# A layer of three branches and an FFN: first projection on raw x, low weight halves on GpSimd, one VectorE form

**Profile.** How to read it: one execution, slowest core, us unless ns; L and a number is a source line. 1 busy time by engine, 2 the same in 40 slices (tenths; PEclk the granted TensorE clock), 3 DMA queues, 4 the chain that set the end, 5 groups by cost and what they waited for, 6 DMA issues and landing times.

```text
span 1029.4 us, 19474 instructions
## 1 busy us (share of the span) xinstructions
PE 1002.2 (97%) x7994; PEld 980.2 (95%) x7994; DVE 623.4 (61%) x970; ACT 381.2 (37%) x544; POOL 282.0 (27%) x212
## 2 busy tenths in 40 slices
PE   5999999999999999999999999999999999999996
PEld 5999989989998999989999999999999999999996
DVE  4799879975547788796533335555540036666453
ACT  4322337653631665525222334433321122322210
POOL 3200000000030001452344334444434454444350
PEclk9999989999999999999999999999999999999997
DMA  7423227323322323415272222323223332321222
GB/s 237 147 83 99 65 62 63 66 63 92 89 73 62 104 83 117 171 41 185 82 248 85 83 86 80 93 92 99 64 62 93 100 110 89 99 66 53 76 59 87
DMA packets 42605, 97.96 MB, mean 95 GB/s; under 512 B 14640, under 2 KB 15536, under 8 KB 42544
## 3 DMA queue, kind: packets, MB, share of 16 engines
q1 hardware_dynamic: 42544, 97.10, 31.8%
HBM read 89.15 MB, written 7.93 MB: 94 GB/s over the span
## 4 chain that ended last, share of the span: by engine, by line
PE 86%; DVE 11%; issue 1%; POOL 1%; ACT 1%; DMA 0%; SPq 0%; DVEq 0%
PE accs L382 79%; DVE temps L1480 2%; DVE ca L1417 2%; DVE w_split L330 1%; PE misc L950 1%; PE misc L1112 1%; PE misc L956 1%; DVE part L444 1%; PE misc L1077 1%; PE misc L963 1%; PE misc L1128 1%; POOL w_split L330 1%; PE misc L1117 1%; PE misc L1096 1%; DVE xbc L2078 0%
## 5 line engine op out<-in xcount | busy, mean ns | idle before, releaser
L382 PE MATMUL accs<-h_split,w_split 128*128 128x272 f32 x4992 | 637.1, 289 | 4.6 <-POOL h_split L580 2.9
L382 PEld LDWEIGHTS accs<-h_split,w_split 128*128 128x128 f32 x4992 | 628.9, 189 | 10.2 <-issue 4.4
L330 POOL TENSOR_TENSOR w_split<-w_raw,w_split 128x1024 fp32r<-128x1024 f32 (+2 forms) x112 | 252.6, 2263 | 445.1 <-ACT w_split L325 422.3
L382 PE MATMUL accs<-branch,w_split 128*128 128x272 f32 x2208 | 284.8, 290 | 0.0
L382 PEld LDWEIGHTS accs<-branch,w_split 128*128 128x128 f32 x2208 | 280.2, 189 | 3.0 <-issue 2.8
L325 ACT ACTIVATE w_split<-w_raw 128x1024 fp32r<-128x1024 f32 (+3 forms) x168 | 160.0, 962 | 238.4 <-PE accs L382 238.2
L1417 DVE SCALAR_TENSOR_TENSOR ca<-part,params,ca 128x512 f32<-128x512 f32 x120 | 83.7, 749 | 0.4
L330 DVE TENSOR_TENSOR w_split<-w_raw,w_split 128x1024 fp32r<-128x1024 f32 (+1 forms) x56 | 62.1, 1109 | 29.0 <-ACT w_split L325 28.8
L2066 DVE TENSOR_TENSOR xbc<-accs,xbc 128x544 f32<-128x544 f32 x16 | 11.6, 725 | 95.6 <-PE accs L382 95.6
L2043 DVE TENSOR_TENSOR temps<-temps,mixed 128x512 f32<-128x512 f32 x22 | 40.7, 1850 | 26.5 <-ACT temps L920 26.5
L768 ACT ACTIVATE temps<-accs,params 128x544 f32<-128x544 f32 x24 | 17.2, 715 | 93.1 <-PE accs L382 93.1
(11 more groups left out here) (253 smaller groups left out, 710.8 us busy)
## 6 DMA issues: line engine op xcount, KB each, us to landing
w_raw<-in_ffn_w_up SPq DMA_DIRECT2D x44, 512.0 KB, 3.6
w_raw<-in_w_in_main SPq DMA_DIRECT2D x28, 512.0 KB, 3.6
w_raw<-in_w_gate SPq DMA_DIRECT2D x24, 512.0 KB, 3.7
w_raw<-in_ffn_w_down SPq DMA_DIRECT2D x16, 384.0 KB, 3.0
w_raw<-in_ffn_w_down SPq DMA_DIRECT2D x16, 320.0 KB, 2.9
xbc<-in_x SPq DMA_DIRECT2D x16, 272.0 KB, 5.7
w_raw<-in_w_in_z SPq DMA_DIRECT2D x8, 512.0 KB, 3.5
w_raw<-in_ssm_w_out SPq DMA_DIRECT2D x8, 512.0 KB, 3.6
```

The lines of the kernel that those rows point to most:

```text
L330: e.tensor_tensor(w_split[:, s, 1, 0:n], w_raw[:, s, 0:n], w_split[:, s, 0, 0:n].bitcast(F32), ALU.subtract).then_inc(w_lo[s], 1)
L382: mm = pe.matmul(accs[:, a, half, 0:HALF], w_split[:, s, wp, k * P:(k + 1) * P], rhs(s, k, xp, half), start=(first and k == 0 and n == 0), ...
```

**Old kernel.**

| what | value |
|---|---|
| time, median of 3 runs (lowest, highest) | 1029.4 us (1029.18, 1032.2) |
| profiled execution: its time, its span | 1031.21 us, 1029.4 us |
| mean granted clock of TensorE, of full speed | 0.988 |
| TensorE busy | 1002.2 us (97%) |
| weight load busy | 980.2 us (95%) |
| VectorE busy | 623.4 us (61%) |
| ScalarE busy | 381.2 us (37%) |
| GpSimd busy | 282.0 us (27%) |
| DMA | 97.96 MB, mean 95 GB/s |

**Task.**

```python
def layer(x, ...):
    h = rmsnorm(x, norm1_g)
    proj = h @ w_in
    a1, a2, z, xbc, dt_raw, u, v = jnp.split(proj, [...], axis=-1)
    ga = a1 * jax.nn.sigmoid(a2)
    ca, new_hist_a = causal_dwconv(hist_a, ga, conf_conv_w, conf_conv_b)   # 31 taps
    y_a = jax.nn.silu(layernorm(ca, conf_ln_g, conf_ln_b)) @ conf_w_out
    xbc_c, new_hist_ssm = causal_dwconv(hist_ssm, xbc, ssm_conv_w, ssm_conv_b)
    ...                                                      # Mamba-2 scan: y_b
    u = jax.nn.gelu(u)
    vn = layernorm(jax.nn.gelu(v), gmlp_ln_g, gmlp_ln_b)
    y_c = (u * chunk_spatial(vn, gmlp_w_s, gmlp_b_s)) @ gmlp_w_out
    gates = jax.nn.sigmoid(h @ w_gate + b_gate).reshape(n, t, N_BRANCH, D_MODEL)
    mixed = gates[:, :, 0] * y_a + gates[:, :, 1] * y_b + gates[:, :, 2] * y_c
    x = x + mixed @ w_o
    up = rmsnorm(x, norm2_g) @ ffn_w_up
    ag, av = up[..., :D_FF], up[..., D_FF:]
    agc, new_hist_ffn = causal_dwconv(hist_ffn, ag, ffn_conv_w, ffn_conv_b)
    x = x + (jax.nn.silu(agc) * av) @ ffn_w_down
    return x, ...
```

**Modification.** In phase A TensorE multiplies the weights with x times the norm's gain, split as it lands (`raw_at`, in buffers of `branch`); the factor of each token is applied to the results of both halves of the gate by VectorE, and `h_split` is made during phase A for the later phases. x is loaded with the first weight slot in between. GpSimd makes all low halves of the weights but the first four, which VectorE makes. The low halves of activations, the products and the sums of two operands in SBUF that VectorE made with tensor_tensor are now made with scalar_tensor_tensor and a scalar of 1.0; the last piece of the diff stands for some forty such places. The order of taps is shifted, and some loads are issued at other places.

```diff
-WARM = (24, 2, 3, 8)
+WARM = (12, 2, 3, 8)
 
 STATE_ORDER = (4, 5, 6, 7, 0, 1, 2, 3)
 STATES_Z = 4
-TAPS_A = (7, 7)
+TAPS_A = (0, 2, 4, 6)
+TAPS_A2 = (2, 4, 4, 5)
 TAPS_V = 6
-TAPS_U = (3, 5, 5, 2)
-TAPS_X = (5, 4, 5, 2, 3, 2, 2, 2, 1, 1, 1, 0)
+TAPS_U = (3, 6, 6, 10)
+TAPS_X = (5, 10, 5, 2, 3, 2, 1, 1, 0, 0, 0, 0)
...
-        def split_lo(e, p, i, s):
+        def split_lo(pool, p, i, s):
             n = p.kb[s] * P
-            e.wait_ge(w_hi[s], i + (p.quad0 + 1))
-            e.tensor_tensor(w_split[:, s, 1, 0:n], w_raw[:, s, 0:n], w_split[:, s, 0, 0:n].bitcast(F32),
+            pool.wait_ge(w_hi[s], i + (p.quad0 + 1))
+            pool.tensor_tensor(w_split[:, s, 1, 0:n], w_raw[:, s, 0:n], w_split[:, s, 0, 0:n].bitcast(F32),
                                ALU.subtract).then_inc(w_lo[s], 1)
...
+        def raw_at(k):
+            return k, 16 + k
...
+            def load_slot(s):
+
+                src, j = w_src("A", 0, s)
+                sp.dma_start(w_raw[:, s, 0:ELEM], src[j]).then_inc(w_landed[s], 16)
+            sp.dma_start(params[:, 0:KD], ins["params"][:, 0:KD]).then_inc(sem("gain_landed"), 16)
             for j in range(KD):
                 sp.dma_start(xbc[:, j], ins["x"][:, j]).then_inc(sem(f"x_landed{j}"), 16)
-                if j == 3:
-                    sp.dma_start(consts[:, :, :], ins["consts"]).then_inc(sem("consts_landed"), 16)
-            sp.dma_start(params[:, :], ins["params"]).then_inc(sem("params_landed"), 16)
-            load_quad(sp, ph["A"], 0)
+                if j == 0:
+                    load_slot(0)
+            load_slot(1)
+            sp.dma_start(consts[:, :, :], ins["consts"]).then_inc(sem("consts_landed"), 16)
+            load_slot(2)
+            load_slot(3)
+            sp.dma_start(params[:, KD:], ins["params"][:, KD:]).then_inc(sem("params_landed"), 16)
...
-            pool.memset(eps[:, :], EPS).then_inc(sem("eps_set"), 1)
-            pool.memset(temps[0:64, 5, 0:TOK], 0.0).then_inc(sem("rows_zero"), 1)
-            pool.memset(line_a[:, :, 0:CKW - 1], 0.0).then_inc(sem("zeros_a"), 1)
-            split_lo(pool, ph["A"], 0, 0)
-            split_lo(pool, ph["A"], 0, 1)
-            for j in range(1, KD, 2):
-                pool.wait_ge(sem("n1_hi"), j + 1)
-                hi, lo = h_parts(j)
-                pool.tensor_tensor(lo, norm_block(j), hi.bitcast(F32), ALU.subtract).then_inc(sem("n1_lo_odd"), 1)
-            split_lo(pool, ph["A"], 0, 2)
-            split_lo(pool, ph["A"], 0, 3)
+            pool.memset(eps[:, :], EPS).then_inc(sem("cleared"), 1)
+            pool.memset(T(4, P), 0.0).then_inc(sem("cleared"), 1)
+            pool.memset(temps[0:64, 5, 0:TOK], 0.0).then_inc(sem("cleared"), 1)
+            pool.memset(line_a[:, :, 0:CKW - 1], 0.0).then_inc(sem("cleared"), 1)
+            def splits(*quads):
+
+                for name, i in quads:
+                    for s in range(SLOTS):
+                        split_lo(pool, ph[name], i, s)
+
+            splits(("A", 1), ("VU", 0))
             pool.wait_ge(acc_free[1], 4)
-            pool.memset(temps[:, 0:2, 0:SKW - 1], 0.0).then_inc(sem("zeros_x"), 1)
-
-            for s in range(SLOTS):
-                split_lo(pool, ph["G0"], 0, s)
+            pool.memset(temps[:, 0:2, 0:SKW - 1], 0.0).then_inc(sem("cleared"), 1)
+            splits(("VU", 1), *(("X", i) for i in range(3)))
+            splits(*(("G2", i) for i in range(4)))
+
+            splits(*(("G0", i) for i in range(4)), ("Z", 0))
...
+            def x_hi(j):
+
                 act.wait_ge(sem(f"x_landed{j}"), 16)
-                if j >= 2:
-                    act.wait_ge(sem("n1_added"), max(j - 2, 1))
-                act.activation(T(j % 2), xbc[:, j], ACT.Square).then_inc(sem("n1_sq"), 1)
-            root("n1", D)
+                act.activation(branch[:, raw_at(j)[0]], xbc[:, j], ACT.Copy, scale=param("norm1_g", j))\
+                    .then_inc(sem("x_hi"), 1)
+
+            def x_square(j):
+
+                if j >= 4:
+                    act.wait_ge(sem("n1_added"), max(j - 4, 1))
+                if j == 3:
+                    act.wait_ge(sem("x_lo"), 1)
+                act.activation(square_of(j), xbc[:, j], ACT.Square).then_inc(sem("n1_sq"), 1)
+
+            def stat_copy(name, dst):
+
+                act.wait_ge(sem("rms_spread"), nth(name))
+                act.activation(halves(dst), stat, ACT.Copy).then_inc(sem(name + "_stat"), 1)
+            act.wait_ge(sem("gain_landed"), 16)
+            x_hi(0)
+            x_square(0)
             split_hi(act, ph["A"], 0, 0)
+            for j in range(1, KD):
+                x_hi(j)
             split_hi(act, ph["A"], 0, 1)
-            for j in range(KD):
-                act.wait_ge(sem("n1_f32"), j + 1)
-                act.activation(h_split[:, j, 0], norm_block(j), ACT.Copy).then_inc(sem("n1_hi"), 1)
+            for j in range(1, KD):
+                x_square(j)
             split_hi(act, ph["A"], 0, 2)
             split_hi(act, ph["A"], 0, 3)
+            root("n1", D)
+            act.activation(rms_scratch[:, 0:1], eps[:, 0:1], ACT.Sigmoid)
+            stat_copy("n1", stat_n1)
 
 
             def evac_a(i, s):
                 if s % 2 == 0:
-                    wait(act, acc_free[1], 2 * i + s // 2 - 1)
-                    act.activation(halves(T(s // 2)), acc(0), ACT.Sigmoid).then_inc(acc_free[0], 1)
-            act_phase(act, "A", evac_a, unroll=True)
+                    b = 2 * i + s // 2
+                    act.wait_ge(acc_free[0], b + 1)
+                    act.activation(T(s // 2), T(s // 2), ACT.Sigmoid).then_inc(sem("a_sigmoid"), 1)
+
+            def beside_a(i, s):
+                if s % 2:
+                    for j in norm_after(2 * i + s // 2):
+                        act.wait_ge(sem("n1_f32"), j + 1)
+                        act.activation(h_split[:, j, 0], norm_block(j), ACT.Copy).then_inc(sem("n1_hi"), 1)
+            act_phase(act, "A", evac_a, unroll=True, between=beside_a)
...
-            pe.wait_ge(sem("consts_landed"), 16)
-            keep_warm(WARM[0])
-            pe.wait_ge(sem("n1_added"), KD - 1)
-            token_sum(T(2))
-            keep_warm(WARM[1])
-            spread_rms("n1")
-            keep_warm(WARM[2])
+            def raw_ready(s, k):
+
+                if s == 0:
+                    pe.wait_ge(sem("x_lo"), k + 1)
+                if (s, k) == (1, 5):
+                    pe.wait_ge(sem("consts_landed"), 16)
+                    pe.wait_ge(sem("n1_added"), KD - 1)
+                    token_sum(T(2))
+                if (s, k) == (1, 7):
+                    spread_rms("n1")
+            pe.wait_ge(sem("cleared"), WARM_ZERO)
+            keep_warm(WARM[0], first=True)
             p = ph["A"]
-            pe_quad(pe, p, 0, h_rhs, n1_ready)
-            pe_quad(pe, p, 1, h_rhs)
+            pe_quad(pe, p, 0, branch_rhs(raw_at), raw_ready)
+            pe_quad(pe, p, 1, branch_rhs(raw_at))
...
+            def w_lo_first(s):
+
+                dve.wait_ge(w_hi[s], 1)
+                dve.scalar_tensor_tensor(out=w_split[:, s, 1], in0=w_raw[:, s], scalar=1.0,
+                                         in1=w_split[:, s, 0].bitcast(F32), op0=ALU.mult, op1=ALU.subtract)\
+                    .then_inc(w_lo[s], 1)
+
+            def x_lo(j):
+
+                dve.wait_ge(sem("x_hi"), j + 1)
+                hi, lo_ = parts_of(raw_at)(j)
+                dve.scalar_tensor_tensor(out=lo_, in0=xbc[:, j], scalar=param("norm1_g", j), in1=hi.bitcast(F32),
+                                         op0=ALU.mult, op1=ALU.subtract).then_inc(sem("x_lo"), 1)
+            x_lo(0)
+            w_lo_first(0)
+            for j in range(1, KD):
+                x_lo(j)
+            w_lo_first(1)
             for j in range(1, KD):
                 dve.wait_ge(sem("n1_sq"), j + 1)
                 if j >= 2:
                     dve.wait_ge(sem("n1_added"), j - 1)
-                dve.tensor_tensor(T(2), T(0) if j == 1 else T(2), T(j % 2), ALU.add).then_inc(sem("n1_added"), 1)
-            rstd("n1")
-            dve.wait_ge(sem("params_landed"), 16)
-
-            def scaled(name):
-                return lambda j: dve.scalar_tensor_tensor(out=halves(norm_block(j)), in0=halves(xbc[:, j]),
-                                                          scalar=param(name, j), in1=stat, op0=ALU.mult, op1=ALU.mult)
-            operand("n1", KD, scaled("norm1_g"), norm_block, h_parts)
-
-            dve.wait_ge(sem("small_landed"), 16 * 7)
-            dve.tensor_copy(head_of[:, :], heads_f32[:, :])
-            link(dve.tensor_copy(w_dt_split[:, 0], w_dt[:, :, :]))
-            dve.tensor_tensor(w_dt_split[:, 1], w_dt[:, :, :], w_dt_split[:, 0].bitcast(F32), ALU.subtract)\
-                .then_inc(sem("dt_w"), 1)
-
-            def lo(name, i, s):
-                split_lo(dve, ph[name], i, s)
-
-            order_next = {"A": ("VU", 0), "VU": ("X", 0), "X": ("G2", 0)}
-
-            def lo_ahead(name, i, s):
```

(173 more changed lines are left out.)

77 lines of the change are left out of this document (33 added, 44 removed).

**Forecast.** The prediction took TensorE to bound nearly the whole span; 10 to 11 us from the earlier third block plus 1 to 2 us from VectorE's shorter chain gave 1017 us, range 1011 to 1022.

**Effect.** Slower: a run takes 1.6% more time than it did.

The changed kernel took 1046.72 us (median of 4 runs, 1045.18 to 1047.99) against 1029.29 us for the kernel before on the same chip: a ratio of 1.0161, 95% interval 1.0141 to 1.0181. It is slower by about 17 us. The profiled execution has a span of 1044.2 us.

The account below looks back on a forecast made before the run.

Parts of the forecast that it names:

- The start: First phase: raw x split as it lands; third output block ends at 32 to 33 us instead of 43.3, 10 to 11 us less.
- VectorE loses 56 low halves at 1.11 us: VectorE, spared these low halves, should have a shorter chain at the second phase's statistics, by 1 to 2 us.
- All later phases follow at TensorE's pace: After the first phase: later phases follow TensorE, so the third block's 10 to 11 us carry through.
- VectorE's relief: Second phase's statistics: a chain through VectorE gets 1 to 2 us shorter without the 56 low halves.
- The factors on the results and the 16 operations for the normalised x: First phase, VectorE: 8 factors on results and 16 operations for normalised x, 0.74 us each, 18 us.
- GpSimd's 2.26 us stay hidden: Weight low halves: GpSimd takes 2.26 us for one but has 6.1 us per block, so that stays hidden.
- The strongest way to slower: First phase: late VectorE scaling holds both accumulators and, with slow GpSimd halves, outweighs the start's gain; about 1035 us, slower 0.03.
- The one form: VectorE's two-operand operations written as scalar_tensor_tensor with scalar 1.0: expected to change little on TensorE's path.

**Why the prediction was wrong.**

The forecast was 1017 us, 12 us faster; the kernel takes 1046.72 us. The main cause is that 56 low weight halves moved from VectorE to GpSimd, whose subtractions hold VectorE's operations meanwhile. With that move alone the kernel took 1047.62 us; with the rest of the change and without the move it took 1028.07 us, against 1029.71 us for the kernel before.

**The start, right in kind and nearly in size.** The prediction let the third output block of the first phase end 10 to 11 us earlier, since raw x is split as it lands. It ended about 9 us earlier, near 34.4 instead of 43.37 us.

**"VectorE loses 56 low halves at 1.11 us", the step that failed.** The sum booked the saving and put at nothing what GpSimd's subtraction does to VectorE meanwhile. A tap that starts just after a subtraction can be held until it ends: one lasted 2.88 us beside a subtraction of 2.44 us, ending 0.55 us after it, instead of about 0.75 us. The Trainium skill has this on the page "SBUF — State Buffer", section "SBUF: two separate sides": VectorE operations with two SBUF inputs and GpSimd operations that read SBUF share a pair of ports under "an exclusive lock, not a bandwidth split", held for the whole instruction. The traces agree: that tap took some 2.1 us longer than a free one. Put into numbers, the 120 taps took 116.4 us instead of 83.2 us with the halves on VectorE, and the 36 operations of the short convolution 37.9 instead of 28.9 us: 42 us in these two groups alone. What VectorE was spared up to phase G2 is 33.7 us, the busy time of its low halves in the kernel before. A move to another engine meant to relieve VectorE thus made its work longer, in just the stretch where it had least room. (The figure of 1.11 us is a mean over two sizes, 1.25 us for 128x1024 and 0.68 us for 128x512, and VectorE took over the first four halves from GpSimd; neither changes the account.)

**"All later phases follow at TensorE's pace", which failed with it.** The prediction took the 10 to 11 us of the start as a gain by itself and added 1 to 2 us for VectorE's relief. The runs show that the start is worth little without the relief. With raw x and the low halves still on VectorE, the gain in the end was 1.6 us, with an interval that includes none. From 30 to 220 us VectorE was busy 170.4 of 190 us before; in that kernel it was busy 183.5. The factors on the results and the 16 operations for the normalised x, some 18 us by the prediction's own estimate, had lain partly in the idle start and lie now in this stretch. The products of G2 start at 218.75 us then, against 219.74 us before, though the third block had started at 29.53 us. TensorE's high busy share hid that VectorE was nearly as full. That this work is what eats the gain is argued from these stretches and was not isolated by a run. What is shown is that the start's gain comes through when VectorE has room: with GpSimd filling zeros in place of those low halves, so that VectorE neither made them nor had its taps held, TensorE ran almost without a break from 27.11 us, G2 started at 202.10 us and the kernel took 1013.25 us. That lies inside the range that was forecast, 1011 to 1022 us. So the hold is what parts the forecast from the result, as far as these runs show; the kernel with zeros leaves the low halves out, and its fill is shorter than the subtraction (1.80 against 2.39 us), so it is no exact measure.

**"GpSimd's 2.26 us stay hidden", true of TensorE.** No wait of TensorE's in the changed kernel, down to 0.3 us, is for a low half of GpSimd's. The cost was hidden from the engine that the prediction watched and fell on the other.

**The strongest way to slower** that the prediction named (about 1035 us, chance 0.03) had the right sign and the wrong weight. It named VectorE's scaling work first, and GpSimd's halves as slow rather than as holding VectorE. The scaling stayed in the kernel of 1028.07 us and cost no more than the start's gain. **The one form** of VectorE's two-operand operations was rightly left out: with tensor_tensor in its place the changed kernel took 1047.55 us.

The page of the kernel before had shown the sign. In the FFN, where GpSimd made every low half already, a VectorE multiplication of 128x512 took 1850 ns on average, while a tap of the same size in the phases without GpSimd took 749 ns:

```profile
L1417 DVE SCALAR_TENSOR_TENSOR ca<-part,params,ca 128x512 f32<-128x512 f32 x120 | 83.7, 749 | 0.4
...
L2043 DVE TENSOR_TENSOR temps<-temps,mixed 128x512 f32<-128x512 f32 x22 | 40.7, 1850 | 26.5 <-ACT temps L920 26.5
```

The two differ in form, which the run with tensor_tensor showed not to matter, and in their neighbour on GpSimd.

**What to carry to other kernels.**

Before work moves from VectorE to GpSimd, compare the same VectorE operation in a stretch with GpSimd at work and in one without: if the mean doubles, each moved operation can also cost VectorE up to its length on GpSimd, here some 2.4 us for a slot of 1024 against the 1.2 us that VectorE was spared. By these runs such a move does not pay where VectorE is nearly full with operations on two SBUF tensors; where VectorE has idle time or reads PSUM it may, which no run here tried. And an earlier start is worth only what the fullest engine of the next stretch has left, by that stretch's busy times and not by the average of the span.

**What the runs showed of the hardware that was not expected.**

GpSimd's subtraction holds VectorE's operations on two SBUF tensors, in either form (128x512 in the FFN took on average 1848 ns with tensor_tensor and 1845 ns with the one form, against some 0.7 us free), and not those that read one operand from PSUM, as this timeline of the changed kernel shows:

```profile
694.43 0.85 DVE L2130 TENSOR_TENSOR temps<-accs,temps 128x272 f32<-128x272 f32 x3
696.33 1.14 DVE L2133 SCALAR_TENSOR_TENSOR branch<-temps,branch 128x544 f32 x1 [1.04 <-ACT branch L967]
...
694.48 2.40 POOL L332 TENSOR_TENSOR w_split<-w_raw,w_split 128x1024 fp32r<-128x1024 f32 x1 [0.73 <-ACT w_split L327]
```

The three pieces from the accumulator (L2130) took 0.85 us together beside GpSimd's operation, and no such piece in the whole kernel took more than 0.444 us; the next one on two SBUF tensors (L2133) was held until after its end at 696.88 us.

GpSimd's fill of SBUF held no tap. But it did hold operations with only one SBUF tensor and a scalar (tensor_scalar), as this timeline of the kernel in which GpSimd fills zeros shows:

```profile
94.97 1.81 POOL L602 MEMSET w_split<- 128x2048 bf16 x1 [4.17 <-ACT w_split L327]
...
95.55 1.50 DVE L1448 TENSOR_SCALAR ca<-part,params 128x512 f32<-128x512 f32 x1
```

This operation took 1.50 us and ended 0.27 us after the fill; the other three of its kind, which ran beside no fill, took 0.53 to 0.54 us. With the move of the low halves alone, one took 2.76 us beside a subtraction. They are few here, so the time of the kernel hardly shows them.

The hold works the other way too. While VectorE went from one operation on SBUF to the next without a gap, three subtractions of the changed kernel took 13.66 us in all; the first of them, from 191.43 us, is the longest of the kernel, 8.557 us against a median of 2.392 us, while the operations beside it kept their usual lengths, as these show:

```profile
191.43 13.66 POOL L332 TENSOR_TENSOR w_split<-w_raw,w_split 128x1024 fp32r<-128x1024 f32 x3 [5.93 <-ACT w_split L327]
...
191.51 1.40 DVE L1448 SCALAR_TENSOR_TENSOR ca<-part,params,ca 128x512 f32<-128x512 f32 x2
192.84 0.79 DVE L1539 SCALAR_TENSOR_TENSOR temps<-temps,params 128x568 f32<-128x568 f32 x1
```
